# Attention value products in four 32-column tiles instead of two 64-column tiles

**Profile.** How to read it: one execution, slowest core, us unless ns; L and a number is a source line. 1 busy time by engine, 2 the same in 40 slices (tenths; PEclk the granted TensorE clock), 3 DMA queues, 4 the chain that set the end, 5 groups by cost and what they waited for, 6 DMA issues and landing times.

```text
span 683.9 us, 13608 instructions; the slowest of 8 cores (678.5 to 683.9 us)
## 1 busy us (share of the span) xinstructions
PE 612.9 (90%) x4440; PEld 235.9 (34%) x4440; DVE 372.3 (54%) x740; ACT 390.7 (57%) x515; POOL 126.0 (18%) x193
## 2 busy tenths in 40 slices
PE   2889988997979999999889899999898989999990
PEld 0356532332223333333333333333232333344440
DVE  2188743326363445355864827274748264578457
ACT  0155578884765666757547466756574867632210
POOL 3258542011001101111111111102110101113022
PEclk9999999998999999999999999999999999999996
DMA  8987719664014333341383353134754314317303
GB/s 126 139 143 116 102 35 161 115 125 62 1 17 79 62 62 64 63 63 16 79 176 82 79 122 49 23 61 93 163 147 101 60 28 62 63 62 187 61 1 123
DMA packets 26772, 57.60 MB, mean 84 GB/s; under 512 B 3024, under 2 KB 5200, under 8 KB 26448
## 3 DMA queue, kind: packets, MB, share of 16 engines
q0 software_dynamic: 21520, 39.36, 37.8%
q1 hardware_dynamic: 5184, 17.38, 7.2%
HBM read 86.65 MB, written 8.39 MB: 139 GB/s over the span
## 4 chain that ended last, share of the span: by engine, by line
PE 78%; DVE 8%; issue 5%; ACT 5%; DMA 3%; POOL 0%; DVEq 0%; ACTq 0%; POOLq 0%
PE PS L257 77%; ACT PT L266 3%; DVE PT L269 2%; DMA SZ<-ws 2%; DMA XT<-xT 1%; ACT G L266 1%; DVE WR L269 1%; DVE D L827 1%; PE PS L405 1%; DVE QB L272 0%; DVE STT L574 0%; DVE G L272 0%; DVE TR L816 0%; DVE O L269 0%; DVE T L272 0%
## 5 line engine op out<-in xcount | busy, mean ns | idle before, releaser
L266 ACT ACTIVATE PT<-PS 128x1024 bf16<-128x1024 f32 (+1 forms) x304 | 293.4, 1018 | 113.7 <-PE PS L257 107.5
L257 PE MATMUL PS<-XT,WROT 128*128 128x512 bf16 x896 | 222.2, 384 | 2.0 <-DVE G L272 1.8
L257 PE MATMUL PS<-PT,VX 128*64 128x512 bf16 (+3 forms) x688 | 99.9, 368 | 26.1 <-DVE PT L269 23.5
L257 PEld LDWEIGHTS PS<-XT,WROT 128*128 128x128 bf16 x896 | 77.6, 98 | 116.7 <-issue 42.9
L276 POOL DMA_DIRECT2D WROT<-wg x100 | 53.4, 537 | 309.0 <-PE PS L257 307.8
L272 DVE SCALAR_TENSOR_TENSOR G<-G,PS 128x512 f32<-128x512 f32 x64 | 43.0, 682 | 83.7 <-PE PS L257 74.0
L257 PE MATMUL PS<-QB,KB 64*128 64x512 bf16 x512 | 80.9, 383 | 6.2 <-ACT PT L266 5.8
L266 ACT ACTIVATE G<-PS,CVH 128x512 f32<-128x512 f32 x64 | 44.0, 688 | 71.4 <-PE PS L257 63.1
L257 PE MATMUL PS<-SZ,XT 128*128 128x384 bf16 (+1 forms) x256 | 58.0, 372 | 17.0 <-DMA XT<-xT 17.0
L257 PE MATMUL PS<-SZ,WR 128*128 128x512 bf16 x256 | 65.0, 386 | 1.2 <-ACT G L266 1.2
L257 PE MATMUL PS<-WR,T 128*128 128x512 bf16 x256 | 60.5, 380 | 0.2 <-DVE T L269 0.2
(11 more groups left out here) (68 smaller groups left out, 448.3 us busy)
## 6 DMA issues: line engine op xcount, KB each, us to landing
WROT<-wg POOLq DMA_DIRECT2D x100, 256.0 KB, 6.3
T<-x SPq DMA_DIRECT2D x8, 512.0 KB, 5.4
out<-T SPq DMA_DIRECT2D x8, 512.0 KB, 2.9
QB<-x SPq DMA_DIRECT2D x6, 512.0 KB, 6.0
out<-QB SPq DMA_DIRECT2D x6, 512.0 KB, 3.4
SZ<-ws POOLq DMA_DIRECT2D x8, 256.0 KB, 8.7
XT<-xT POOLq DMA_DIRECT2D x2, 1024.0 KB, 10.5
WR<-wo POOLq DMA_DIRECT2D x8, 256.0 KB, 18.4
```

Source lines behind the costliest of these rows:

```text
L257: s.op("pe", lambda e: e.matmul(out, lhsT=lhsT, rhs=rhs, start=start, stop=stop, skip_group_check=skip), reads=reads, writes=writes)
L266: s.op("act", lambda e: e.activation(out=out, in_=in_, func=func, **kw), reads=reads, writes=writes)
```

**Timings so far.**

| | before |
|---|---|
| time, median of 3 | 685.99 us (684.99 to 686.03) |
| the profiled execution: its own time | 685.42 us |
| its span, slowest core (range of the cores) | 683.9 us (678.5 to 683.9) |
| PE busy | 612.9 us (90%), 4440 matmuls |
| PEld busy | 235.9 us (34%), 4440 loads |
| ACT busy, DVE busy | 390.7 us (57%), 372.3 us (54%) |
| granted TensorE clock, slowest core | 0.974 of full speed |

**Reference program.**

```python
h = x @ w_in
qa, ka, va, za, qb, kb, vb, zb, ga, gb = split(h)
ya = windowed_sink_attention(qa, ka, va, sink_a)            # A: 8 heads of 64, 2 kv heads, +-128 tokens
ya = (ya * silu(za)) @ w_proj_a
qh, kh = axial_rope(rms_norm(qb)), axial_rope(rms_norm(kb))
yb = blockwise_global_attention(qh, kh, vb)                 # B: 8 heads of 64, 2 kv heads, all tokens
yb = (yb * silu(zb)) @ w_proj_b
y  = (sigmoid(ga + b_a) * ya + sigmoid(gb + b_b) * yb) @ w_out
out = layer_norm(DN_ALPHA * x + y)
# inside both mixers: out = softmax(q k^T / 8) v
```

**Modification.**

`pv` issues four matmuls for a part in place of two: each takes 32 of the value columns of a head and writes 32 rows of bank XBK, and two of them in a row read the same columns of PT. The columns of PT that each matmul reads, the sums and the order of the work stay as they were. The scheduler's `_need_sync` is changed too: an operation of ScalarE, VectorE or GpSimd that depends on one at most 24 places earlier on its own engine, in place of 8, waits for it on a semaphore.

```diff
@@ -76,7 +76,7 @@
         if p.eng == o.eng and not o.dma:
             if p.eng == "pe":
                 return False
-            if o.pos - p.pos > 8:
+            if o.pos - p.pos > 24:
                 return False
         return True
 
@@ -786,14 +786,14 @@
             def pv(self):
                 vb = 0 if self.kind == "A" else 128
                 for n_, (j, a, b) in enumerate(self.parts):
-                    for h in range(2):
-                        rows = slice(64 * h, 64 * h + 64)
+                    for q in range(4):
+                        h = q // 2
                         if self.kind == "B":
                             sta, sto = self.idx == 0, self.last
                         else:
                             sta, sto = self.idx == 0 and n_ == 0, True
-                        mm(PS[rows, XBK, a:b], VX[:, j, vb + 64 * h:vb + 64 * h + 64], PT[:, self.slot, h, a:b], sta, sto,
-                           [("V", j), ("PT", self.slot)], pk(XBK, h), skip=True)
+                        mm(PS[32 * q:32 * q + 32, XBK, a:b], VX[:, j, vb + 32 * q:vb + 32 * q + 32],
+                           PT[:, self.slot, h, a:b], sta, sto, [("V", j), ("PT", self.slot)], pk(XBK, h), skip=True)
```

**Predicted.** The prediction took TensorE as the bound: 7.7 us in mixer B plus 1.9 us in A, 9.6 us at most, counted as 7.5 us after waits, with under 1 us added by the wait distance; forecast 678.5 us, range 674.5 to 685.5.

**Outcome.** Change in run time: -1.3%.

The kernel with the change takes 677.73 us (median of 4, 675.47 to 678.75) against 686.01 us of the kernel before; the ratio is 0.9871, with a 95% interval of 0.9836 to 0.9907. The change makes the kernel faster by 8.3 us by the medians, and by 1.3% or 8.8 us by the ratio. The profiled execution took 676.84 us, and its slowest core has a span of 675.0 us. The median granted TensorE clock of its two dies is 0.980 and 0.979 of full speed, and it was 0.979 and 0.980 before, so the clock is not what changed.

A forecast was written before the change was run, and what follows sets the result against it.

The forecast's parts named there:

- Where TensorE is the bound: From about 90 to 603 us, TensorE was said to bound the kernel, with 78% of the chain that ended last.
- Four narrow tiles stream as fast as two wide ones: A batch's eight 32-column value products should stream as fast as its four 64-column ones, with the doubled weight loads hidden.
- The strongest counter-case: Four extra loads per batch, not hidden, cost about 0.12 us over 176 batches, 21 us in all; time about 697 us.
- The price of a border: About 0.12 us paid on TensorE at each change of tile shape, as between value products and ones.
- the deductions: Parts of the saving in mixers A and B expected lost to waits, leaving 7.5 us of at most 9.6 us.
- 9.6 us for 80 borders: Most that could be saved between value products and ones: 64 changes in mixer B (7.7 us), 16 in A (1.9 us).
- mixer A's wait for VectorE: Wait for VectorE's bias products in mixer A, up to 23.5 us, should take back most of A's 1.9 us.
- some of mixer B's part: Some of mixer B's 7.7 us should go where ScalarE's exponentials end last; no separate size given.
- The wait distance: The wider distance adds waits on operations long done, on engines that are not the bound: under 1 us.

**Why the prediction was right.**

The main cause: the value products now have the same tile shape as the ones that follow them, so the change of shape between them, some 0.11 us on TensorE, is gone 80 times. Three gaps between kernels with 32-column and with 64-column value products follow the number of places where ones stand right behind value products: 4.5 us (within 1.7 us) with 32 such places, 8.8 us (within 2.4) with the 80 of the change as made, 17.4 us (within 2.9) with 144. That is 0.14, 0.11 and 0.12 us a place. The kernels of a pair differ in the wait distance too, which alone did nothing. Their mean granted clocks lie between 0.976 and 0.979; at 0.45 us for 0.001, an estimate from the cores of one execution, the clock can account for some 1.5 us of a gap, but not for its growth from 4.5 to 17.4 us.

- **Where TensorE is the bound.** The forecast took what TensorE saves in the attention as time saved. It leaned on TensorE's 78% of the chain of work that ended last, which is a share of the whole span; from 90 to 604 us alone, TensorE's matmuls are 80.7% of the chain. 80 places at the 0.11 us that the timelines show make 8.8 us, and 8.8 us were measured by the ratio, 8.3 us by the medians.
- **Four narrow tiles stream as fast as two wide ones.** The forecast took this over from the ones, which ran as four 32-column tiles abreast already. Eight 32-column value products ahead of dense work take 0.55 us from start to start, as four 64-column ones did. The 688 additional weight loads cost nothing that the trace shows: the eight loads of a batch keep the load path busy for 0.12 us at its start, where the four wider ones took 0.14 us. The strongest counter-case, in which the additional loads are not hidden and the kernel takes 697 us, did not come about.
- **The price of a border.** The forecast read 0.12 us from groups that took 0.55 to 0.56 us where their columns needed 0.43 us. The step from value products to ones fell from 0.55 to 0.44 us. With 64-column value products and 64 more groups of ones, each bringing one more border, the kernel got 6.9 us slower, 0.11 us for each; with 32-column value products the same 64 groups cost nothing (a ratio to the kernel before of 0.9847, and 0.9871 without them).
- **The Trainium skill on this.** The page "TensorEngine Tiling (Array Packing)", section "Key Properties", says that a change of the tiling mode, not of the tile alone, drains TensorE. The traces agree in that each change of shape costs 0.10 to 0.12 us here and a step between groups of one shape costs nothing; that it is a drain, they do not show. The page "TensorE: Matmul & The Clock Gate", section "The mechanism", says in its list of what overlaps that weight loads overlap with running matmuls only where their group of rows differs. The traces do not agree: all these tiles take the full 128 rows, and in the kernel after the ones' first loads (at 305.18 us) run beside value products that are still streaming until the ones start at 305.39 us.
- **What the deductions were worth.** From 9.6 us for 80 borders at 0.12 us, the forecast came down to 7.5 us. It let mixer A's wait for VectorE take back most of A's 1.9 us: that wait grew by about 1 us (median of the cores 23.5 to 24.6 us), so rather half than most of it. It also let some of mixer B's part go where ScalarE's exponentials end last: that wait did not grow (6.4 to 6.6 us before, 5.9 to 6.3 us after, where the trace is whole), so nothing shows of this deduction. A border is 0.11 us rather than 0.12 us, which makes up for part of it. That 7.5 us came so close to 8.3 us is in part luck: the interval of the measurement (0.9836 to 0.9907 of 686 us, a gain of 6.4 to 11.3 us) holds both and can't judge terms of 1 us.
- **The wait distance.** The wider distance at which an engine waits for its own earlier operations was put at under 1 us. Alone it gave 687.05 us against 687.40, a ratio of 0.9998 (0.9986 to 1.0011): nothing.

What a border consists of is not settled. Before the change, the first load of the ones came only 0.01 us ahead of its matmul; after it, the load ran 0.21 us ahead, under the value products. Whether the 0.11 us are the emptying of the array or the load that can't be hidden (a mean of 96 ns each) the runs don't tell apart: both go and come together.

**What to carry to other kernels.**

On a TensorE-bound stretch, compare the time from the start of one group of matmuls to the start of the next with what its columns need at the dense rate. Where each group has a fixed surplus and neighbouring groups differ in tile shape, give neighbours the same shape, or place groups of the same shape side by side. Narrower tiles were no loss here, where as many ran abreast as fill the array: 0.55 us for eight of 32 columns as for four of 64. What a change removes is then counted in borders, and the same count can be raised or lowered on purpose to test it.

**What the runs showed of the hardware that was not expected.**

Once value products and ones shared a shape, dividing the ones into 144 groups in place of 80 was free (a ratio to the kernel before of 0.9847 with 144 groups, 0.9871 with 80): here the price hangs on the changes of shape, not on the number of groups or on writing to another PSUM bank, which changes from value products to ones in both kernels. And the loads of the ones run ahead under the value products when the shape is the same: PEld's idle time ahead of the ones' loads fell from 30.2 to 15.0 us over the span, and the long stretches in it from 29.9 to 0.2 us.
